# Router logits on four column strips, positions ahead of the last row transposition, and three expert slabs split during routing

**Trace summary.** One profiled execution on the slowest core, in us unless ns is written; L12 is line 12 of the kernel. 1 busy time (PEld: TensorE's weight loads), 2 busy tenths in 40 slices (PEclk: granted clock), 3 DMA queues, 4 the chain that ended last, 5 costly groups with the idle time before them and its releaser, 6 DMA issues.

```text
span 1750.7 us, 22939 instructions
## 1 busy us (share of the span) xinstructions
PE 1598.4 (91%) x8712; PEld 1304.7 (75%) x8712; DVE 1246.5 (71%) x1092; ACT 981.6 (56%) x881; POOL 138.2 (8%) x130
## 2 busy tenths in 40 slices
PE   5869999889899769879999999999999999999991
PEld 2449999688785547558888888888888888888881
DVE  2455544377783642368888888888888888889884
ACT  1134443243332432357787777777777777777771
POOL 0000000014541331100000000000000000000001
PEclk9679999989999969679999999999999999999996
DMA  9965555765468325769999999999999999999972
GB/s 322 375 219 168 172 172 175 246 225 180 155 217 287 133 72 193 263 245 369 380 375 383 369 383 382 366 391 379 367 388 368 378 375 372 387 375 370 389 277 88
DMA packets 249295, 513.45 MB, mean 293 GB/s; under 512 B 9977, under 2 KB 69545, under 8 KB 249217
## 3 DMA queue, kind: packets, MB, share of 16 engines
q1 hardware_dynamic: 243691, 492.49, 78.5%
q0 software_dynamic: 4768, 17.37, 2.6%
q10 hardware_dynamic: 766, 2.65, 0.4%
HBM read 498.58 MB, written 14.35 MB: 293 GB/s over the span
## 4 chain that ended last, share of the span: by engine, by line
PE 78%; DVE 10%; DMA 4%; POOL 3%; issue 2%; ACT 2%; SPq 0%; POOLq 0%; DVEq 0%; ACTq 0%
PE wide L477 22%; PE wide L478 22%; PE wide L479 22%; POOL phase L1799 2%; DVE phase L1498 2%; PE wide L910 1%; PE wide L537 1%; PE wide L526 1%; DVE w_lo L1727 1%; POOL phase L1805 1%; DMA ring<-in_ada_ffn_w 1%; DVE w_lo L393 1%; DMA ring<-in_cache_v 1%; DMA ring<-in_ada_mix_w 1%; ACT w_hi L1225 1%
## 5 line engine op out<-in xcount | busy, mean ns | idle before, releaser
L1727 DVE TENSOR_TENSOR w_lo<-ring,w_hi 128x2048 fp32r<-128x2048 f32 x336 | 768.1, 2290 | 116.2 <-ACT w_hi L1225 115.0
L1225 ACT ACTIVATE w_hi<-ring 128x2048 fp32r<-128x2048 f32 x336 | 643.3, 1919 | 212.4 <-PE wide L479 212.3
L477 PE MATMUL wide<-w_hi,xe_hi 128*128 128x512 f32 x896 | 355.5, 397 | 7.8 <-DVE xe_lo L1732 6.0
L479 PE MATMUL wide<-w_hi,xe_lo 128*128 128x512 f32 x896 | 349.9, 391 | 0.0
L478 PE MATMUL wide<-w_lo,xe_hi 128*128 128x512 f32 x896 | 349.5, 390 | 0.0
L477 PE MATMUL wide<-tHi,w_hi 128*128 128x264 f32 x672 | 198.4, 295 | 28.1 <-DVE mLo L1416 28.1
L393 DVE TENSOR_TENSOR w_lo<-ring,w_hi 128x2048 fp32r<-128x2048 f32 (+1 forms) x58 | 138.9, 2399 | 109.4 <-ACT w_hi L974 108.9
L478 PE MATMUL wide<-mLo,w_hi 128*128 128x264 f32 x736 | 212.4, 289 | 0.0
L477 PEld LDWEIGHTS wide<-w_hi,xe_hi 128*128 128x128 f32 x896 | 168.6, 188 | 45.8 <-issue 6.4
L479 PEld LDWEIGHTS wide<-w_hi,xe_lo 128*128 128x128 f32 x896 | 168.6, 188 | 36.0
L478 PEld LDWEIGHTS wide<-w_lo,xe_hi 128*128 128x128 f32 x896 | 168.9, 188 | 33.4
(11 more groups left out here) (276 smaller groups left out, 1708.4 us busy)
## 6 DMA issues: line engine op xcount, KB each, us to landing
ring<-in_moe_w SPq DMA_DIRECT2D x336, 1024.0 KB, 7.2
ring<-in_ffn_w SPq DMA_DIRECT2D x30, 1024.0 KB, 5.3
ring<-in_ada_mix_w SPq DMA_DIRECT2D x24, 1024.0 KB, 7.8
ring<-in_ada_ffn_w SPq DMA_DIRECT2D x24, 1024.0 KB, 14.3
ring<-in_w_q SPq DMA_DIRECT2D x12, 1024.0 KB, 8.8
ring<-in_cache_k SPq DMA_DIRECT2D x24, 512.0 KB, 4.9
ring<-in_cache_v SPq DMA_DIRECT2D x24, 512.0 KB, 6.5
ring<-in_w_kv SPq DMA_DIRECT2D x8, 1024.0 KB, 6.7
```

The source lines that it names most:

```text
L477: pe.matmul(out, a[0], b[0], start=start, stop=False, skip_group_check=True)
L479: return pe.matmul(out, a[1], b[0], start=False, stop=stop, skip_group_check=True)
L1225: act.activation(w_hi[:, (NSPLIT + k) % PAIRS, :], ring[:, slot, :], ACT.Copy).then_inc(hi_done, 1)
L1727: dve.tensor_tensor(w_lo[:, i, :], ring[:, slot, :], w_hi[:, i, :].bitcast(F32), ALU.subtract).then_inc(lo_done, 1)
```

**Starting point.**

| what | value |
|---|---|
| median of three executions | 1749.13 us |
| the profiled execution, its own time | 1752.45 us |
| its span | 1750.7 us |
| busy share of the span: TensorE, VectorE, ScalarE | 91%, 71%, 56% |
| TensorE busy in 717 to 760 us, granted clock | 32.41 of 43.00 us, 0.58 |
| DMA share of that stretch | 0.49 |
| TensorE busy in 900 to 1200 us, granted clock | 299.49 of 300.00 us, 1.00 |
| DMA share of that stretch | 1.02 |

**Reference program.**

```python
def moe_swiglu(h, w_router, b_router, w1, w3, w2):       # h: 264 tokens x 1024
    logits = (h @ w_router) + b_router                   # 8 experts
    top_v, top_i = lax.top_k(logits, 2)
    gates = jax.nn.softmax(top_v, axis=-1)
    dense_gate = jnp.sum(jax.nn.one_hot(top_i, 8) * gates[..., None], axis=-2)
    out = 0
    for e in range(8):                                   # each w1, w3, w2: 1024 x 3584
        out = out + dense_gate[..., e:e + 1] * swiglu(h, w1[e], w3[e], w2[e])
    return out
```

**Change tried.** Router weights are copied by ScalarE into `c32`, 32 columns wide for each chunk. The logits are then two groups of four products, each on its own strip of 32 output rows, with the 264 tokens as the moving side; the first group starts on the first half of `hT`. VectorE adds the bias (now a column) while it copies the strips to `std`, and three small products with `fold` sum the strips and put tokens on partitions. The row transpositions are placed around these; the positions come ahead of the last one, and the load of the experts (for the overflow flag) after it in another bank. ScalarE splits the high halves of the first three expert slabs before its row copies, and its exponentials come after those copies. VectorE splits one low half before it takes the positions, and two after it has written the scatter's rows. Four small set-up operations of VectorE move ahead of the modulation of `hT`.

```diff
@@ -180,7 +180,7 @@
         rstd = sb("rstd", [P, NT])
         small = sb("small", [P, KC, NB])
         rw = sb("rw", [P, KC, NE])
-        rb = sb("rb", [1, NE])
+        rb = sb("rb", [NE, 1])
         flag = sb("flag", [P, 1], I32)
         PHASE = 12840
         phase = sb("phase", [P, PHASE])
@@ -283,6 +283,7 @@
         row = over("row", "phase", 11864, [P, 2, 2, 3], I32)
         tail_s = at(11880, 3, 4)
         r_d = at(11896, 2, 3)
+        rb_strip = at(11904, 1)
 
         back = ring[:, 0:3, :].rearrange("p a (b n) -> p (a b) n", n=D)
         fout = ring[:, 3:6, 0:D]
@@ -326,8 +327,8 @@
         a_scored, a_max, a_exp, a_sum, a_norm, a_turned, a_copied, a_out, a_hi, a_taken = (sem(n) for n in (
             "a_scored", "a_max", "a_exp", "a_sum", "a_norm", "a_turned", "a_copied", "a_out", "a_hi", "a_taken"))
         wo_taken = sem("wo_taken")
-        lg_summed, lg_max, lg_exp, sel_ready, pos_summed = (sem(n) for n in (
-            "lg_summed", "lg_max", "lg_exp", "sel_ready", "pos_summed"))
+        rw_spread, lg_strips, lg_evicted, lg_summed, lg_max, lg_exp, sel_ready, pos_summed, load_summed = (sem(n) for n in (
+            "rw_spread", "lg_strips", "lg_evicted", "lg_summed", "lg_max", "lg_exp", "sel_ready", "pos_summed", "load_summed"))
         ht_turned, ht_taken = sem("ht_turned"), sem("ht_taken")
         x2_turned, x2_taken = sem("x2_turned"), sem("x2_taken")
         gate_turned, gate_rows, gate_spread, gate_taken = (sem(n) for n in ("gate_turned", "gate_rows", "gate_spread", "gate_taken"))
@@ -437,7 +438,7 @@
                 if n == RING - 1:
                     sp.dma_start(poolw[:, :, :, :], w["pool_w"][0].rearrange("g (k p) n -> p g k n", p=P)).then_inc(in_pool, 16)
                     sp.dma_start(rw[:, :, :], w["router_w"][0].rearrange("(k p) n -> p k n", p=P)).then_inc(in_router, 16)
-                    sp.dma_start(rb[:, :], w["router_b"]).then_inc(in_router, 16)
+                    sp.dma_start(rb[:, :], w["router_b"].rearrange("a n -> n a")).then_inc(in_router, 16)
 
             def experts(e, c, first=False):
                 for k, (m, j, half) in enumerate(eslabs):
@@ -831,31 +832,46 @@
             ada_columns(3, 5)
 
 
-            pe.wait_ge(h_ready, 8)
-            pe.wait_ge(in_router, 32)
-            for c, n in ((0, P), (1, P), (2, NB)):
-                for k in range(KC):
-                    pe.matmul(bank[0][0:n, NE * c:NE * (c + 1)], hT[:, k, P * c:P * c + n], rw[:, k, :], start=(k == 0), stop=False)
-                mm = pe.matmul(bank[0][0:n, NE * c:NE * (c + 1)], ones[0:1, 0:n], rb[0:1, :], start=False, stop=True)
-            mm.then_inc(lg_summed, 1)
-
-            for k in range(KC):
+            def logit_strips(hf):
+
+                pe.wait_ge(rw_spread, 1)
+                pe.wait_ge(h_ready, 7 + hf)
+                for i in range(4):
+                    mm = pe.matmul(bank[1][32 * i:32 * (i + 1), 0:NT], c32[:, 4 * hf + i, :], hT[:, 4 * hf + i, :], start=(hf == 0), stop=(hf == 1))
+                mm.then_inc(lg_strips, 1)
+
+            def token_rows(k):
+
                 if k >= 2:
                     pe.wait_ge(ht_taken, k - 1)
                 for c, n in ((0, P), (1, P), (2, NB)):
                     mm = pe.transpose(bank[2 + k % 2][0:n, P * c:P * (c + 1)], hT[:, k, c * P:c * P + n], ident)
                 mm.then_inc(ht_turned, 1)
 
+            logit_strips(0)
+            token_rows(0)
+            token_rows(1)
+            logit_strips(1)
+            token_rows(2)
+            pe.wait_ge(lg_evicted, 1)
+            for c, n in ((0, P), (1, P), (2, NB)):
+                mm = pe.matmul(bank[0][0:n, NE * c:NE * (c + 1)], std[:, P * c:P * c + n], fold[:, 0:NE], start=True, stop=True)
+            mm.then_inc(lg_summed, 1)
+            for k in range(3, 7):
+                token_rows(k)
+
             pe.wait_ge(sel_ready, 1)
             rows = (P, P, NB)
             for c in range(3):
                 for k in range(c + 1):
                     n = rows[k]
-                    pe.matmul(bank[1][0:rows[c], NE * c:NE * (c + 1)], (before if k == c else ones)[0:n, 0:rows[c]], sel[0:n, k, :],
-                              start=(k == 0), stop=(k == c))
+                    mm = pe.matmul(bank[1][0:rows[c], NE * c:NE * (c + 1)], (before if k == c else ones)[0:n, 0:rows[c]], sel[0:n, k, :],
+                                   start=(k == 0), stop=(k == c))
+            mm.then_inc(pos_summed, 1)
+            token_rows(7)
             for k in range(3):
-                mm = pe.matmul(bank[1][:, 3 * NE:4 * NE], ones[0:rows[k], :], sel[0:rows[k], k, :], start=(k == 0), stop=(k == 2))
-            mm.then_inc(pos_summed, 1)
+                mm = pe.matmul(bank[0][:, 3 * NE:4 * NE], ones[0:rows[k], :], sel[0:rows[k], k, :], start=(k == 0), stop=(k == 2))
+            mm.then_inc(load_summed, 1)
             for k in range(KC):
                 if k >= 2:
                     pe.wait_ge(x2_taken, k - 1)
@@ -1198,31 +1214,38 @@
                 if j == 2:
                     norm(6, xT)
 
+            act.wait_ge(ada_used, 48)
+            act.wait_ge(in_router, 32)
+            act.activation(c32[:, :, 0:NE], rw[:, :, :], ACT.Copy)
+            act.activation(c32[:, :, NE:NE + 1], c32[:, :, NE + 1:NE + 2], ACT.Copy).then_inc(rw_spread, 1)
+
+            use = [[k for k in range(PER_E) if (NPRE + k) % RING == r] for r in range(RING)]
+
+            def expert_high(e, c, k):
+
+                slot, ahead = (NPRE + k) % RING, k // PER_E
+                act.wait_ge(pair_used, e * PER_E + (NSPLIT + c * NE * PER_E + k - PAIRS + 1))
+                act.wait_ge(slab_in[slot], e * (16 * len(use[slot])) + (
+                    before_experts[slot] + 16 * ((c * NE + ahead) * len(use[slot]) + use[slot].index(k % PER_E) + 1)))
+                act.activation(w_hi[:, (NSPLIT + k) % PAIRS, :], ring[:, slot, :], ACT.Copy).then_inc(hi_done, 1)
+
+            for k in range(PAIRS):
+                expert_high(0, 0, k)
+            for k in range(KC):
+                act.wait_ge(ht_turned, k + 1)
+                act.activation(htok[:, 0:2, P * k:P * (k + 1)], bank[2 + k % 2][:, 0:256].rearrange("p (c n) -> p c n", c=2), ACT.Copy)
+                act.activation(htok[0:NB, 2, P * k:P * (k + 1)], bank[2 + k % 2][0:NB, 256:384], ACT.Copy).then_inc(ht_taken, 1)
             act.wait_ge(lg_max, 1)
             for q in range(3):
                 ins = act.activation(r_c[:, q, :], lg[:, q, :], ACT.Exp, bias=r_s[:, q, 0:1])
             ins.then_inc(lg_exp, 1)
             for k in range(KC):
-                act.wait_ge(ht_turned, k + 1)
-                act.activation(htok[:, 0:2, P * k:P * (k + 1)], bank[2 + k % 2][:, 0:256].rearrange("p (c n) -> p c n", c=2), ACT.Copy)
-                act.activation(htok[0:NB, 2, P * k:P * (k + 1)], bank[2 + k % 2][0:NB, 256:384], ACT.Copy).then_inc(ht_taken, 1)
-            for k in range(KC):
                 act.wait_ge(x2_turned, k + 1)
                 act.activation(x2tok[:, 0:2, P * k:P * (k + 1)], bank[4 + k % 2][:, 0:256].rearrange("p (c n) -> p c n", c=2), ACT.Copy)
                 act.activation(x2tok[0:NB, 2, P * k:P * (k + 1)], bank[4 + k % 2][0:NB, 256:384], ACT.Copy).then_inc(x2_taken, 1)
 
             act.sem_inc(silu_done, 1)
             act.sem_inc(y0_copied, 1)
-
-            use = [[k for k in range(PER_E) if (NPRE + k) % RING == r] for r in range(RING)]
-
-            def high(e, c, k):
-
-                slot, ahead = (NPRE + k) % RING, k // PER_E
-                act.wait_ge(pair_used, e * PER_E + (NSPLIT + c * NE * PER_E + k - PAIRS + 1))
-                act.wait_ge(slab_in[slot], e * (16 * len(use[slot])) + (
-                    before_experts[slot] + 16 * ((c * NE + ahead) * len(use[slot]) + use[slot].index(k % PER_E) + 1)))
-                act.activation(w_hi[:, (NSPLIT + k) % PAIRS, :], ring[:, slot, :], ACT.Copy).then_inc(hi_done, 1)
 
             def gathered_high(e, c, ahead):
                 act.wait_ge(xe_turned, e * 2 + (2 * (c * NE + ahead) + 2))
@@ -1243,7 +1266,7 @@
                     if (m, j, half) == (2, FCH - 2, 0):
                         turned_high(FCH - 1)
                     if k + PAIRS < PER_E or not last:
-                        high(e, c, k + PAIRS)
+                        expert_high(e, c, k + PAIRS)
                     if (m, half) == (1, 1):
                         act.wait_ge(pair_used, used_by(e, c, 1, j))
                         act.wait_ge(up_ready, count(FCH, j + 1))
@@ -1258,8 +1281,9 @@
                 act.activation(ye[0:SLOTS, 0:512], bank[6][0:SLOTS, :], ACT.Copy).then_inc(y0_copied, 1)
 
             def experts(c):
-                for k in range(PAIRS):
-                    high(0, c, k)
+                if c:
+                    for k in range(PAIRS):
+                        expert_high(0, c, k)
                 gathered_high(0, c, 0)
                 with act.Fori(0, NE - 1) as e:
                     expert(e, c, False)
```

(36 more changed lines are left out.)

**Estimate beforehand.** The prediction took the first expert product, with TensorE busy from there on, to set the end: 5.4 us from the earlier gate plus 3.4 us from the removed splits, 1749.1 - 8.8 = 1740.3 us, range 1736.5 to 1745.

**Outcome.** Change in run time: -0.20%.

The changed kernel takes 1745.23 us (median of ten executions, 1744.17 to 1749.27) against 1749.20 us for the kernel before, run beside it (median of ten): 4.0 us less by the medians. The ratio, taken over all executions and not from the medians, is 0.9980 with a 95% interval of 0.9970 to 0.9989, which is 1.9 to 5.2 us less. In a second session it took 1743.72 us (median of seven) against 1749.36 us, a ratio of 0.9966 (0.9950 to 0.9982). In both it is faster, by less than the 8.8 us that were forecast.

The account below looks back on a forecast made before the run.

Parts of the forecast that it names:

- TensorE is busy from the first expert product on, so the gain is what that product gains.: Expert stage: TensorE runs without a gap from the first product, at 758.72 us, so the kernel ends earlier by that product's gain.
- The logits come 6.4 us earlier, near 719.4 us.: Router logits: two strip groups at 0.9 us each plus about 2.5 us more; ready near 719.4 us instead of 725.82 us.
- The scatter starts some 9 us earlier.: Row list and scatter, begun at 736.60 us before: positions no longer wait for all eight transpositions, gaining some 9 us.
- The gate comes about 5.4 us earlier.: Spread gate, got by VectorE at 748.21 us before: about 5.4 us earlier, though two low splits (4.4 us) stand ahead.
- The refills start earlier too, so no transfer should fall short; the gate alone sets the start.: Weight ring: its three refills start earlier too, so no transfer should fall short behind; no time was booked for it.
- its strongest way to the other side: Refills and VectorE's long splits stretch scatter and row read by over 9 us, eating all gain: about 1750 us.
- Taking the splits out behind the gate returns 3.4 us.: Behind the gate: the rows' low half no longer waits for three low splits, from 753.84 to 757.28 us; 3.4 us.
- The sum: Whole gain: 5.4 us from the gate plus 3.4 us from the splits, 8.8 us.
- The base: Starting point of the forecast: 1749.1 us for the kernel before, with gate and split times read from its profile.

**Why the forecast had the side right and the size too large.**

The main cause of the outcome: the change shortens the way to the row list by strips and by moving the positions, and then gives much of the gain back, because its early splits free slots of the weight ring just as the token rows are scattered to memory. The refills and the scatter share the DMA engines. The scatter's last data landed 6.0 us after its last issue instead of 2.0 us. With the refills alone held back until the first rows were read, it was 1.9 us, and the first expert product came 3.0 us earlier. That kernel took 1741.69 us, 7.4 us less than the kernel before beside it, where the changed kernel was 4.0 us less in one session and 5.6 us in another.

Two marks are used below: the modulation of `hT` ends just ahead of the logits (716.84 us before, 715.00 us after), and the stretch from there to the first expert product is called the routing (41.9 us before, 36.6 us after). Point by point:

- *TensorE is busy from the first expert product on, so the gain is what that product gains.* Right. From it to the end of the span it is 992.0 us before and 991.9 us after.
- *The logits come 6.4 us earlier, near 719.4 us.* Half right, and the time of 719.43 us was met by luck: 1.8 us of it are the earlier end of the modulation. From that end the logits took 9.0 us before and 4.4 us after, 4.6 us less. The forecast's own terms, 0.9 us for the second group (which needs the whole of `hT`) and 2.5 us behind it, give 3.4 us behind the modulation: 720.2 us and 5.6 us earlier. The strips are about as cheap as thought: a group of four over 264 columns took 1.11 us. The 1.0 us lost against these terms is ScalarE's third high split, which stands ahead of its row copies; a transposition waits for these, and the sum of the strips waits for that transposition. In three profiles of kernels with that split the logits came 4.11 us after it began, whatever `hT` did. In a fourth, in which it began 2.6 us earlier, they came 3.15 us behind the modulation, and with the early splits taken out 3.4 us behind it. The chain of waits says it too: its piece ahead of the logits is the arrival of an expert slab, not the modulation.
- *The scatter starts some 9 us earlier.* It did, 9.2 us in the traces, but from the end of the modulation it is 7.3 us (19.8 us before, 12.4 us after).
- *The gate comes about 5.4 us earlier.* Near: VectorE got it 6.8 us earlier (741.37 us against 748.21 us), 5.0 us measured from the end of the modulation.
- *The refills start earlier too, so no transfer should fall short; the gate alone sets the start.* This is the step that failed. The sum has no term for the scatter's chain. By an estimate from the two traces the rows would have been in at 740.5 us without any stretch (the scatter's start at 727.42 us, 7.3 us of issues and 2.0 us of landing as before, 3.8 us for the read), 3.3 us ahead of the gate, which was taken at 743.84 us. But the chain grew by 6.4 us: 2.4 us by GpSimd's issues (9.7 us for six instead of 7.3 us), which VectorE's long splits slowed, and 4.0 us by the landing. The rows came at 746.96 us, 3.1 us behind the gate, and they set the start. The slower issues alone would have stayed hidden: in the kernel with the refills held back they were as slow, and the gate set the start. The forecast named this very mechanism as its strongest way to the other side; it came about at some two thirds of the 9 us feared there. Those 9 us would not have eaten all of the gain either: added to 740.5 us they put the rows at 749.5 us and the first product, 4.6 us behind them, at 754.1 us, still before 758.72 us.
- *Taking the splits out behind the gate returns 3.4 us.* As an account of one profile right, as a gain not. With all three early splits taken out the kernel took 1743.35 us, no more than with them: behind the turning of the first rows they return 3.4 us (8.0 us to the first product without them, 4.6 us with them), and ahead of it, on the scatter and ahead of the logits, they cost 4.0 us. In the kernel before, without strips to make room, the early splits alone made it slower, 1752.94 us against 1749.04 us.
- *The sum.* Measured from the end of the modulation in the first two profiles, it is 5.0 us of the gate and 3.4 us behind it, less the 3.1 us for which the rows were late: 5.3 us where 8.8 us were forecast.
- *The base.* Both late terms (5.4 us of the gate, 3.4 us of the splits) rest on one execution, 1752.45 us, that ran 3.3 us above the median, and in which the gate was spread over the partitions near the lower clock level (granted clock 0.54): VectorE waited 7.2 us for it, and 5.0 us in a second profile of the same kernel (0.78). That profile's routing is 39.5 us against 41.9 us, and in it the low half waited 2.2 us for the splits and not 3.4. Set against 39.5 us, the routing of the changed kernel, 36.6 and 37.4 us in two profiles, is 2.9 and 2.1 us less; set against 41.9 us, 5.3 and 4.5 us less. The medians, 4.0 and 5.6 us less, lie at the upper end of these. How often the kernel before spreads its gate at either clock was not measured, nor why the modulation ended earlier in every profile with the strips (713.08 to 715.00 us in five) than in those without (715.44 to 717.19 us in three).

The Trainium skill's page DMA: Bandwidth & Descriptors, section SWDGE vs HWDGE vs iDMA, says that transfers issued by GpSimd and those of the hardware queues enter the same DMA engines by different internal queues, between which an engine takes turns. By that rule the scatter shares with the refills rather than passing them, and the traces agree: its way from issue to landing was 8.7 us with refills beside it, and 3.7 us with them held back (4.1 us before).

The Trainium skill's page SBUF — State Buffer, section Who interferes with whom, says that a VectorE instruction with two inputs in SBUF contends with a GpSimd instruction that reads SBUF. The low split is such an instruction, and the scatter reads its indices there. The traces agree: an issue that takes 0.9 to 1.1 us took 2.67, 1.82 and, under two splits moved onto it, 5.45 us. By what port they collide no run here shows.

**What to carry to other kernels.**

Work moved ahead into an idle stretch also moves what it sets free: ask which transfers start then, and what on the chain shares the DMA engines with them. Here one wait on the load queue brought the first expert product 3.0 us forward. And where a term of a forecast is 1 or 2 us long, take it from more than one profile, or at least note how far the profiled execution lies from the median.

**What the runs showed of the hardware.**

- Six indirect scatters of GpSimd are issued at about 1 us each with 0.3 us between them. Two splits of VectorE in a row over them (128x2048, two inputs, 2.29 us each) stretched the first two issues from 1.07 and 0.99 us to 2.67 and 1.82 us; moved onto the sixth, they stretched it from 0.88 us to 5.45 us, and it ended 0.8 us after the second split did (737.16 and 737.92 us).
- 2 MB of scattered rows had landed 2.0 us after the last issue on engines that were otherwise free, and 6.0 us after it where three refills of 1 MB had been issued since 723 us, the last of them still under way.
- Two profiles of one kernel differ by 2.4 us in a stretch of 42 us, and 2.2 us of that lie in four products over 512 columns, at a granted clock of 0.54 and 0.78.
